# Up projections as seven products of half blocks, and a norm factor moved behind the down projection

### What does this kernel compute?

```python
# first block, once a layer
f = (jax.nn.silu(x @ w_gate[l]) * (x @ w_up[l])) @ w_down[l]
x = _layernorm(ALPHA * x + f, ln2_g[l], ln2_b[l])

# second block, twice a layer (ffn1, ffn2)
def rms_norm(x, g, eps=RMS_EPS):
    y = xf * lax.rsqrt(jnp.mean(xf * xf, axis=-1, keepdims=True) + eps)
    return (y * g.astype(jnp.float32)).astype(x.dtype)
def swiglu(x, w_gate, w_up, w_down):
    return (jax.nn.silu(x @ w_gate) * (x @ w_up)) @ w_down
h = x + 0.5 * swiglu(rms_norm(x, ffn1_norm[l]), ffn1_gate[l], ffn1_up[l], ffn1_down[l])
```

### Which lines change?

In pairs 1 to 7 of the nine (pairs 0 and 8 stay plain on the up side), the two up chunks become seven products too, through the same four PSUM banks as the gates. One function now serves both sides; the up weights of these pairs are summed on VectorE and split on VectorE and ScalarE, no longer on GpSimd. Two sums (S1, S4) are written over their units in raw, so that a unit pair has four splits (a, S23, b, S4), and a slot of raw comes free only with the last. Each side prepares the weights of the same side of the next pair. In the second block the ups are no longer multiplied by scale_by; the output of the down projection is, ahead of its addition to resid.

```diff
-LO_PARTS = ("a", "S23", "S1", "A22", "S4")
+LO_PARTS = ("a", "S23", "b", "S4")
+                if n in PAIRED_UNITS:          # GpSimd
+                    pool.wait_ge(weights_lo.sem, len(LO_PARTS) * (PAIRED_UNITS[n] + 1))
...
             def ffn_paired(tag):               # TensorE
-                with loop(pe, tag, PAIRED - 1) as i:
-                    gate_products(tag, "pair", i)
-                    for k in range(2):
-                        project((tag, "pair", "up", k), v_bank)
-                gate_products(tag, "last", PAIRED - 1)
+                side_products(tag, "zero", "gate", 0)
+                for k in range(2):
+                    project((tag, "zero", "up", k), v_bank)
+                with loop(pe, tag, PAIRED - 3) as i:
+                    for side in SIDES:
+                        side_products(tag, "pair", side, i + 1)
+                for side in SIDES:
+                    side_products(tag, "seven", side, PAIRED - 2)
+                side_products(tag, "last", "gate", PAIRED - 1)
...
# side_products: p1 to p7 as in gate_products, with these waits
+                if side == "up":
+                    pe.wait_ge(*c11_read.after((tag, at, "gate", "c11")))
+                multiply(bank_11, w11, x11).then_inc(*multiplied.done((*key, "p1")))
+                multiply(bank_22, s2, t2).then_inc(*multiplied.done((*key, "p6")))
+                pe.wait_ge(*c21_read.before((*key, "c21")))
+                multiply(bank_21, s3, t3).then_inc(*multiplied.done((*key, "p7")))
+                pe.wait_ge(*c12_read.before((*key, "c12")))
+                multiply(bank_12, s1, t1).then_inc(*multiplied.done((*key, "p5")))
+                pe.wait_ge(*act_step.after((*key, "p1")))
+                multiply(bank_11, w12, x21, True).then_inc(*multiplied.done((*key, "p2")))
+                pe.wait_ge(*combined.after((*key, "u3")))
+                multiply(bank_21, w22, t4, True).then_inc(*multiplied.done((*key, "p4")))
+                pe.wait_ge(*combined.after((*key, "c22")))
+                multiply(bank_12, s4, x22, True, ...).then_inc(*multiplied.done((*key, "p3")))
...
+            def up_side(tag, at, j):           # ScalarE
+                keep_p1(key)
+                if at == "seven":
+                    return
+                sums_hi(tag, at, "up")
+                act.wait_ge(*multiplied.after((*key, "p2")))
+                a_hi(tag, at, "up", j + 1)
+                act.wait_ge(*multiplied.after((*key, "p4")))
+                b_hi(tag, at, "up")
+                act.wait_ge(*multiplied.after((*key, "p3")))
+                last_sum_hi(tag, at, "up")
...
# ScalarE, gate side of the second block: keep_p1, sums_hi, a_hi after p2, b_hi after p4, then
+                    for k, name in ((1, "c21"), (0, "c12")):
+                        act.wait_ge(*value.after((*key, name)))
+                        act.activation(work[:, k, :], work[:, k, :], ACT.Silu).then_inc(*gated.done((*key, k)))
                     if at != "last":
-                        pair_sums_hi(tag, at)
+                        last_sum_hi(tag, at, "gate")
...
+            def weight_sums(tag, at, side, j): # VectorE
+                dve.tensor_tensor(total[:, 1, :], w11, w21, ALU.subtract).then_inc(*weights_summed.done((*key, "S3")))
+                dve.tensor_tensor(w21, w21, w22, ALU.add).then_inc(*weights_summed.done((*key, "S1")))
+                dve.wait_ge(*weights_summed.after((*key, "S1")))
+                dve.tensor_tensor(total[:, 0, :], w21, w11, ALU.subtract).then_inc(*weights_summed.done((*key, "S2")))
...
+            def combine_22(key, c22, ahead=lambda name: None):
+                dve.tensor_tensor(u2, parts[:, 0, :], bank_22, ALU.add).then_inc(*combined.done((*key, "u2")))
+                dve.tensor_tensor(u3, u2, bank_21, ALU.add).then_inc(*combined.done((*key, "u3")))
+                ahead("u3")                    # weight_sums of the next pair
+                dve.tensor_tensor(c22, u3, bank_12, ALU.add).then_inc(*combined.done((*key, "c22")))
...
+            def up_side(tag, at, f, j):
+                combine_22(key, of(1, 1), with_sums)
+                dve.tensor_tensor(of(0, 0), work[:, 0:1, HALVES[0]], bank_11.unsqueeze(1), ALU.mult
+                                  ).then_inc(*up11_read.done((*key, "c11")))
+                if more:
+                    a_lo(tag, at, "up")
+                combine_21(key, of(1, 0))
+                if more:
+                    side_lo(tag, at, "up", "S23")
+                dve.tensor_tensor(of(1), of(1), work[:, 1:2, :], ALU.mult).then_inc(*product.done((tag, at, 0)))
+                if more:
+                    side_lo(tag, at, "up", "b")
+                combine_12(key, of(0, 1))
+                dve.tensor_tensor(of(0, 1), of(0, 1), work[:, 0:1, HALVES[1]], ALU.mult
+                                  ).then_inc(*product.done((tag, at, 1)))
+                if more:
+                    side_lo(tag, at, "up", "S4")
...
# VectorE, gate side of the second block
+                    combine_22(key, work[:, 1, HALVES[1]], with_sums)
                     dve.tensor_tensor(work[:, 0, HALVES[0]], bank_11, scale_by[:, HALVES[0]], ALU.mult
+                                      ).then_inc(*c11_read.done((*key, "c11")))
+                    if more:
+                        a_lo(tag, at, "gate")
+                    combine_21(key, work[:, 1, HALVES[0]])
+                    if more:
+                        side_lo(tag, at, "gate", "S23")
+                    scale_part(1, slice(0, S), value.done((*key, "c21")))
+                    if more:
+                        side_lo(tag, at, "gate", "b")
+                    combine_12(key, work[:, 0, HALVES[1]])
+                    scale_part(0, HALVES[1], value.done((*key, "c12")))
+                    if more:
+                        side_lo(tag, at, "gate", "S4")
...
+            def add_half(key, cut, previous=None):   # down, second block
+                if previous:
+                    dve.wait_ge(*v_read.after(previous))
+                step(dve.scalar_tensor_tensor(out=work[:, 3, cut], in0=v_bank(key)[:, cut], scalar=0.5, in1=scale_by[:, cut],
+                                              op0=ALU.mult, op1=ALU.mult), (*key, "scaled"))
+                dve.tensor_tensor(resid[:, key[2], cut], resid[:, key[2], cut], work[:, 3, cut], ALU.add
+                                  ).then_inc(*v_read.done(key))
```

More of the change, by code:

```diff
@@ L66 @@
                   ffn2=[DEPTH * B1_UNITS + B2_UNITS * l + FFN_UNITS + B2_PROJ + DC for l in range(DEPTH)])
-GATE_UNITS = {}
+PAIRED_UNITS = {}
 for start in FFN_STARTS["ffn"] + [FFN_STARTS[tag][l] for l in range(DEPTH) for tag in ("ffn1", "ffn2")]:
     for j in range(PAIRED):
-        GATE_UNITS[start + 2 * PLAIN + 4 * j] = len(GATE_UNITS)
-LO_PARTS = ("a", "S23", "S1", "A22", "S4")
+        for side in range(2 if 0 < j < PAIRED - 1 else 1):
+            PAIRED_UNITS[start + 2 * PLAIN + 4 * j + 2 * side] = len(PAIRED_UNITS)
+SIDES = ("gate", "up")
+LO_PARTS = ("a", "S23", "b", "S4")
 H_ORDER = (2, 3, 4, 5, 0, 1, *range(6, FC))
@@ L874, in split @@
                 def split(name):
-                    pe.wait_ge(weights_lo.sem, weights_lo.number((tag, "first", name)) + len(LO_PARTS) * j)
-                pe.wait_ge(*c11_read.before((tag, at, "c11")))
-                pe.wait_ge(*c12_read.before((tag, at, "c12")))
+                    if at == "zero":
+                        pe.wait_ge(*weights_lo.after((tag, "first", side, name)))
+                    else:
+                        pe.wait_ge(weights_lo.sem, weights_lo.number((tag, "zero", side, name)) + len(SIDES) * len(LO_PARTS) * (j - 1))
@@ L879, in gate_products @@
+                key = (tag, at, side)
+                if side == "up":
+                    pe.wait_ge(*c11_read.after((tag, at, "gate", "c11")))
+                else:
+                    pe.wait_ge(*c11_read.before((*key, "c11")))
+                    if at != "zero":
+                        pe.wait_ge(*(up11_read.after((tag, "seven", "up", "c11")) if at == "last" else
+                                     up11_read.before((tag, at, "up", "c11"))))
                 split("a")
-                multiply(bank_11, w11, x11).then_inc(*multiplied.done((tag, at, "p1")))
+                multiply(bank_11, w11, x11).then_inc(*multiplied.done((*key, "p1")))
@@ L887, in gate_products @@
+                split("b")
+                pe.wait_ge(*c12_read.before((*key, "c12")))
                 pe.wait_ge(*x_lo.after((tag, "t", 0)))
[L888 to L891, removed]
+                multiply(bank_12, s1, t1).then_inc(*multiplied.done((*key, "p5")))
@@ L1506, in first_pair_hi, with all_pairs @@
                 act.wait_ge(*w_used.after((tag, "up1", 0)))
-                pair_a_hi(tag, "first", 0)
-                pair_22_hi(tag, "first", 0)
-                pair_sums_hi(tag, "first")
+                a_hi(tag, "first", "gate", 0)
+                sums_hi(tag, "first", "gate")
```

(206 more changed lines are left out.)

253 lines of the change are left out of this document (92 added, 161 removed).

### What did one profiled run look like?

One profiled execution on the slowest core, in us unless ns is written; L12 is line 12 of the kernel. 1 busy time (PEld: TensorE's weight loads), 2 busy tenths in 40 slices (PEclk: granted clock), 3 DMA queues, 4 the chain that ended last, 5 costly groups with the idle time before them and its releaser, 6 DMA issues.

```text
span 3105.5 us, 46781 instructions
## 1 busy us (share of the span) xinstructions
PE 3076.8 (99%) x17462; PEld 2646.5 (85%) x17462; DVE 1738.1 (56%) x2750; ACT 923.1 (30%) x1800; POOL 1837.9 (59%) x2485
## 2 busy tenths in 40 slices
PE   8999999999999999999999999999999999999999
PEld 7878998898789988899887789988899887789987
DVE  5576545275765452866527567661667336567641
ACT  4454222054542220622212332220323022332210
POOL 5346447673364476544978374478545977374494
PEclk9999999999999999999999999999999999999999
DMA  5112322231123322232332123223222332122231
GB/s 187 48 42 82 108 102 95 95 107 44 42 82 108 106 98 89 75 108 101 102 112 89 48 82 108 102 95 102 95 98 98 103 111 89 41 96 104 92 110 67
DMA packets 83062, 284.53 MB, mean 92 GB/s; under 512 B 9531, under 2 KB 15068, under 8 KB 82652
## 3 DMA queue, kind: packets, MB, share of 16 engines
q1 hardware_dynamic: 77484, 273.70, 26.0%
q10 hardware_dynamic: 5424, 8.79, 0.8%
HBM read 278.79 MB, written 3.67 MB: 91 GB/s over the span
## 4 chain that ended last, share of the span: by engine, by line
PE 94%; DVE 3%; ACT 2%; issue 0%; DMA 0%; DVEq 0%; ACTq 0%
PE bank_v L591 21%; PE bank_v L593 20%; PE bank_v L592 20%; PE bank_s L867 6%; PE bank_s L869 6%; PE bank_s L868 6%; PE bank_a L591 2%; PE bank_a L593 2%; PE bank_a L592 2%; PE bank_v L993 1%; PE bank_a L972 1%; PE bank_s L1133 1%; PE bank_s L1011 1%; PE bank_v L1148 1%; DVE t_sum L2146 0%; PE bank_s L1136 0%
## 5 line engine op out<-in xcount | busy, mean ns | idle before, releaser
L565 POOL TENSOR_TENSOR w_lo<-raw,w_hi 128x512 fp32r<-128x512 f32 x808 | 1085.6, 1344 | 64.6
L591 PE MATMUL bank_v<-xn_hi,w_hi 128*128 128x512 f32 (+1 forms) x1680 | 641.3, 382 | 8.0 <-DVE xn_lo L1934 8.0
L592 PE MATMUL bank_v<-xn_lo,w_hi 128*128 128x512 f32 (+1 forms) x1680 | 635.1, 378 | 0.0
L593 PE MATMUL bank_v<-xn_hi,w_lo 128*128 128x512 f32 (+1 forms) x1680 | 634.8, 378 | 0.0
L561 POOL TENSOR_TENSOR zero<-zero 128x1 f32<-128x1 f32 x808 | 250.0, 309 | 569.0 <-PE bank_v L593 421.0
L562 POOL CAST w_hi<-raw 128x512 fp32r<-128x512 f32 x808 | 545.2, 675 | 0.1
L591 PE MATMUL bank_v<-h_hi,w_hi 128*128 128x512 f32 (+1 forms) x1122 | 422.9, 377 | 0.0
L593 PE MATMUL bank_v<-h_hi,w_lo 128*128 128x512 f32 (+1 forms) x1122 | 422.5, 377 | 0.0
L592 PE MATMUL bank_v<-h_lo,w_hi 128*128 128x512 f32 (+1 forms) x1122 | 422.5, 377 | 0.0
L554 POOL TENSOR_TENSOR zero<-zero 128x1 f32<-128x1 f32 x54 | 28.5, 529 | 602.4 <-DVE w_lo L2189 602.4
L591 PEld LDWEIGHTS bank_v<-xn_hi,w_hi 128*128 128x128 f32 x1680 | 316.7, 189 | 66.1 <-issue 8.7
(11 more groups left out here) (413 smaller groups left out, 6419.4 us busy)
## 6 DMA issues: line engine op xcount, KB each, us to landing
raw<-in_w_stream SPq DMA_DIRECT2D x516, 512.0 KB, 3.3
rope<-in_rope ACTq DMA_DIRECT2D x2, 1024.0 KB, 6.2
da_v<-t_rows ACTq DMA_DIRECT2D x2, 1024.0 KB, 7.1
out<-resid SPq DMA_DIRECT2D x8, 256.0 KB, 2.3
t_rows<-t_row ACTq DMA_DIRECT2D x1, 1536.0 KB, 7.2
resid<-in_x ACTq DMA_DIRECT2D x5, 256.0 KB, 7.1
mla_v<-in_alibi ACTq DMA_DIRECT2D x2, 512.0 KB, 6.6
resid<-in_x SPq DMA_DIRECT2D x3, 256.0 KB, 9.3
```

The costliest lines, as they stand in the source:

```text
L565: ins = pool.tensor_tensor(w_lo[:, u, cut], raw[:, u, cut], w_hi[:, u, cut].bitcast(F32), ALU.subtract)
L591: pe.matmul(out, lhs_hi, rhs_hi, start=first, stop=False)
L592: pe.matmul(out, lhs_hi, rhs_lo, start=False, stop=False)
L593: return pe.matmul(out, lhs_lo, rhs_hi, start=False, stop=last)
```

### How long did it take before?

| | before |
|---|---|
| time, median of three | 3107.88 us |
| the profiled execution: time / span | 3107.27 us / 3105.5 us |
| TensorE (PE) busy | 3076.8 us (99%) |
| VectorE (DVE) busy | 1738.1 us (56%) |
| ScalarE (ACT) busy | 923.1 us (30%) |
| GpSimd (POOL) busy | 1837.9 us (59%) |
| chain that ended last | PE 94%, DVE 3%, ACT 2% |
| mean granted TensorE clock | 0.998 |

### What happened to the run time?

The kernel now needs 3.6% more time.

The kernel after takes 3220.77 us (median of 4, 3219.83 to 3221.99), the one before took 3107.9 us beside it: a ratio of 1.0362, 95% interval 1.0344 to 1.038. It is slower by 113 us.

The account below looks back on a forecast made before the run. The prediction took a VectorE chain of work and waits for ScalarE to bound the pairs: 102 us lost over six stages, plus about 3 us for second operations after last down chunks, giving 3212 us, range 3165 to 3255.

Parts of the forecast that it names:

- The chain: VectorE's work plus its waits for ScalarE, per pair: some 23.3 us in the first block, 24.1 us in the second.
- The waits: VectorE waiting for ScalarE: after S2, 2.1 us of rounding, about 0.7 us covered; at a gate side's end, about 1.1 us.
- their overlap: Part of VectorE's summed operation times in a pair that runs overlapped: about 1.3 us.
- the waits forecast for TensorE in each side: In each side, p5 waits for c12, and p4 and p3 for u3 and c22; no separate size given.
- TensorE's floor: TensorE's products alone: 1.46 us each, 10.2 us a side against 10.8 us plain; gain 0.55 us a pair, 23 us over 42.
- The loss of a stage: Seven pairs per feed-forward stage lose about 13 us in the first block (twice), 19 us in the second (four times): 102 us.
- a lead: At the start of each feed-forward stage TensorE keeps some lead, reducing what the seven pairs lose; no separate size given.
- The step that failed: The second operation after each last down chunk adds about 3 us over four stages.
- The other side: ScalarE runs ahead, VectorE's waits vanish and TensorE keeps the pace: 3088 us; chance of faster 0.09.

### Why was the prediction right, and where its terms were off?

3212 us (3165 to 3255) was forecast, with slower at 0.88; 3220.8 us was measured. The main cause of the outcome is the one the forecast gave: splitting the up weights on VectorE and ScalarE makes a chain of VectorE work and of waits for ScalarE that is longer than TensorE's products. A pair (two gate and two up chunks) in the second block took 23.98 us, 20.98 us before; 19.94 us of it were VectorE's work and 4.04 us its waits for ScalarE. When ScalarE only rounded a, the next pair's first weight unit, ahead of the weight sums S2 and S3, with all work in place, the kernel fell from 3220.8 to 3105.5 us; when it also rounded S4 ahead of the last SiLU, to 3087.1 us.

- The chain: 23.3 us a pair was forecast for the first block and 24.1 us for the second; 22.98 and 23.98 us were measured. The waits were forecast as about 1.4 us in each side and 1.1 us at the end of a gate side; the trace has 1.41, 1.41 and 1.22 us in the second block. In the first block the terms that the forecast names add up to about 22.5 us, 0.8 us short of its 23.3 us; the trace has 0.5 us of these: its three waits there are 1.42, 2.01 and 1.00 us, the longest in the gate side, where a SiLU stands ahead of the rounding of a as well. The work could be summed from durations of the kernel before because an operation of a given shape cost the same after: 1.22 to 1.23 us for 1024 columns, 0.68 to 0.69 us for 512, 0.41 to 0.43 us for 256. In the second block the durations add up to 21.4 us a pair, as forecast, and their overlap took off 1.4 us, where 1.3 us was put. Of the waits forecast for TensorE in each side, that of p5 for c12 is there (1.27 and 1.04 us), that of p3 for c22 in the up side alone (0.37 us), that of p4 for u3 not at all.
- How a chain forms on an engine that is 62% busy: VectorE's operations start in the order of the program, so one that waits 1.41 us for ScalarE holds all behind it. VectorE's work, 19.94 us, was by itself just under TensorE's 20.1 us; once the slack was that small, each wait for ScalarE lengthened the pair by about its own size: without the two waits of 1.41 us it was 2.90 us shorter. With 1.94 us of VectorE's work taken out of the up side, the pair shortened by 1.93 us, with the wait ahead of it still 1.41 us.
- TensorE's floor was mis-sized: 1.46 us a product, 10.2 us a side and a gain of 0.55 us a pair were read from the interval between a copy of p1 and the split of a on ScalarE, which probably holds a hand-over as well. With TensorE setting the pace (ScalarE reordered, first block) the pair took 20.13 us, 10.07 us a side, so TensorE alone would have 0.85 us a pair to gain, an estimate of 36 us over 42 pairs, not 23 us.
- The loss of a stage was mis-sized: 13 us in the first block and 19 us in the second were forecast, on a lead that TensorE would keep at the start. By the copy of p1 in the last pair of each stage (at 2955.07 us before and 3069.14 us after in the sixth), the two stages of the first block cost 16.0 and 14.7 us, those of the second 22.3, 20.6, 19.9 and 20.6 us: 114 us where 102 us was forecast. There was no lead: already the pair ahead of the seven, whose ups are still plain, took 22.3 to 24.9 us from the copy of p1 in its gate side to the next pair's. This error of 12 us and the next one, of 3 us, run opposite ways.
- The step that failed: the second operation after each last down chunk was to add about 3 us over four stages. With the norm factor moved alone, the kernel took 3105.8 us against 3107.6 us, and the time from one such chunk to the one three stages later stayed 1485 us; only behind the last, where nothing but the final norm follows, did the end come about 0.4 us later. TensorE has no wait at the end of the first such stage, neither before nor with the factor moved; that the next projection covers the added 0.69 us with its first chunks is the likely reading, which was not tested by itself.
- The other side, 3088 us if TensorE kept the pace, was not what the change as made does; it is what the change gives with both waits gone, 3087.1 us. That the two figures agree is partly chance: the forecast had a gain of 23 us and a cost of 3 us, where 14 x 0.85 + 28 x 0.67 us would be a gain of 30.7 us (a pair took 20.13 and 20.31 us), and 20.4 us was measured. Some 8 us of the rest are waits of TensorE: ahead of such products they come to 10.5 us, to 2.5 us in the kernel before. Most of them (7.5 us, in three of the six stages) are p3 waiting for c22 in the pair ahead of those with products on both sides, where three weight sums now stand ahead of c22 on VectorE; that these cause it was not tested, and about 2 us stay open.

The page Perfetto Trace Analysis of the Trainium skill (section Identifying the Most-Contended Engine) ranks engines by occupancy and optimizes the fullest first; its section Optimization Strategy then asks for the gaps on that engine and the semaphores behind them. Here the occupancies of a pair lie close, 19.67 us for VectorE and 20.34 us for the weight loads of 23.98 us, and neither fills it; it was the gaps, 4.04 us on VectorE, that told what to change.

### What carries over to other kernels?

When work moves to an engine that seems half idle, sum its operations over the stage that counts, and add the hand-overs in program order: an engine at 62% of the span can be full, waits included, where it matters. When two engines pass work back and forth, let the one that is waited for do first what needs no result of the other: a reordering on ScalarE was worth 115 us here, with no operation removed. And a term for an operation at the end of a stage is to be checked against what the next stage has to do meanwhile; here it cost nothing that could be measured where a projection followed.

### What did the runs show that was not expected?

The releaser named by the profile for TensorE's p5, the split of b, ended 0.43 us ahead of the matmul; the other operation that p5 waits for in the kernel, c12, came right behind it on VectorE and ended 0.11 us ahead, so it was c12 that let p5 go. A dependent operation on VectorE costs more than its neighbours: S2, which waits for S1 just ahead of it, starts 0.72 us after S1, where operations of the same size without such a wait start 0.60 us apart (1377.18 to 1377.90 us, and 1376.58 to 1377.18 us).
